# In the gated recurrence, the key products move from GpSimd to VectorE and two orders of issue change

## The chip, the cores and the metric

The kernel runs on one core of one Trainium2 chip. The metric is the device time of one launch in microseconds (us). TensorE multiplies matrices, VectorE (DVE in the rows) and ScalarE (ACT) do elementwise work, GpSimd (POOL) does elementwise work on SBUF only, and SyncE (SP) issues most of the weight transfers.

## The reference, cut to what matters

The reference is three transformer blocks after each other, in float32, for a batch of 1, 256 tokens and 1024 features. The change touches one piece of the first block, the recurrence of its second layer, with 6 heads of 128 key and 128 value features:

```
def hgrn2_chunkwise(q, k, v, log_f):
    ...
    def step(state, inp):
        q_, k_, v_, g_ = inp
        b = jnp.cumsum(g_, axis=2)
        b_last = b[:, :, -1:, :]
        diff = jnp.where(causal, b[:, :, :, None, :] - b[:, :, None, :, :], 0.0)
        decay = jnp.where(causal, jnp.exp(diff), 0.0)
        attn = jnp.einsum('bhtsk,bhsk->bhts', q_[:, :, :, None, :] * decay, k_)
        o = (jnp.einsum('bhts,bhsv->bhtv', attn, v_)
             + jnp.einsum('bhtk,bhkv->bhtv', q_ * jnp.exp(b), state))
        state = (jnp.exp(b_last)[:, :, 0, :, None] * state
                 + jnp.einsum('bhsk,bhsv->bhkv', k_ * jnp.exp(b_last - b), v_))
        return state, o
```

The score of a query at t and a key at s is a sum over features of q, k and a decay that depends on the feature, so it is not one plain product.

## The kernel before

The program is a row of stages with a block of instruction lists for each engine. The stage touched is `hgrn_attention`; ahead of it stands the projection stage "in_b", and behind it `memory_attention_b`, the output projection, the router and the routed experts. Weights come through a ring of slots that SyncE fills as slots come free; the stage touched uses none of them.

The stage has n = 12 rounds. Round m is head h = m // 2 and half t = m % 2 of the 256 tokens (128 tokens each). The decay between two tokens of a half is split at the midpoint of the smallest aligned group that holds both, which gives seven levels (group halves of 64, 32, ..., 1). At each level the query is multiplied by its decay from the midpoint and the key by its decay up to it, and a matmul gives the level's scores. An eighth matmul, without decays, serves the diagonal, and in rounds with t = 1 a ninth gives the scores of the second half's queries against the first half's keys ("cross"). A round consists of:

- `exponents(m)` on TensorE: 4 matmuls of 512 columns (L2929) sum logs of the gates into PSUM banks 0 and 1, for 8 x 128 columns.
- ScalarE's `Exp` of 128x1024 (L2981) writes the decays, in two sets of 8 that alternate by round.
- `decay(m)` on VectorE: the queries times seven levels, 128x896 (L3011), and one 128x128 product for the cross scores (L3014 where t = 0, L3016 where t = 1).
- GpSimd, at the same time: the keys times seven levels, 128x896 (L2997), announced by the semaphore `keys_decayed`.
- the scores on TensorE: 7 products (L2955), the diagonal (L2957) and, where t = 1, cross (L2961), into banks 2 and 3 or 4 and 5 by turns. A float32 matmul is recorded as two instructions, so that a round has 14 + 2 (+ 2).
- `mask(m)` on VectorE: the 128x1024 scores times the masks of the levels, in PSUM (L3024), a copy of the cross scores where t = 1 (L3027), and the sum over the eight levels (L3028).
- per head, `outputs(h)` on TensorE (L2940 to L2942) and a copy to SBUF on ScalarE (`copy_out`, L2974).

The order on each engine is written out by hand. VectorE runs decay(0), then for each m decay(m+1) and mask(m). TensorE runs exponents(0) and (1), then for each m the scores of m, exponents(m+2) and, where t = 0, the outputs of the head before. The products of queries and of keys have two buffers each, which scores(m) sets free for m+2; `decay(m)` therefore waits for `scores_done` of m-2, and the `Exp` of m for the decays of m-2 to be used by VectorE and by GpSimd. On VectorE, L3011, L3014 and L3016 take both inputs from SBUF; so does L2997 on GpSimd. Behind the last scores TensorE runs 16 narrow matmuls of other work (`modulation_columns`, L1514), whose result VectorE takes at the end (L3037).

Of the kernel before, what the change touches and what calls it, by code (L numbers as in the profile page):

```python
# [29 lines left out]
ALU = mybir.AluOpType  # L30
# [3 lines left out]
P = 128  # L34
S = 256
TT = S // P
# [1474 lines left out]
def modulation_columns(k, v, bank, first, end):  # L1511

    for i in range(first, end):
        last = k.nc.tensor.matmul(k.ps[:, bank, i - first:i - first + 1], v.ada_sums[i // 4][:, (i % 4) * P:(i % 4 + 1) * P], k.ones[:, 0:1],  # L1514
                                  start=True, stop=True)
    return last
# [1111 lines left out]
HEADS1 = 6  # L2628
# [268 lines left out]
def hgrn_attention(k, v):  # L2897

    nc = k.nc
    n = HEADS1 * TT
    with stage(k, "hgrn_attention") as st:
        sums_ready, exp_done, decayed = st.sem("sums_ready"), st.sem("exp_done"), st.sem("decayed")
        scores_done, attn_ready = st.sem("scores_done"), st.sem("attn_ready")
        out_ready, out_read, dve_order = st.sem("out_ready"), st.sem("out_read"), st.sem("dve_order")
        ada_summed = st.sem("ada_summed")
        keys_decayed = st.sem("keys_decayed")  # L2910
        levels = v.levels_hi
        log_parts = [x.rearrange("p c n -> p (c n)") for x in v.log_parts]

        def halves(m, x):
            return x[:, (m % 2) * 7:(m % 2) * 7 + 7, :]

        def score_bank(m):
            return 2 + 2 * (m % 2)

        @st.block.tensor  # L2920
        def _(pe):
            def exponents(m):
                h, t = divmod(m, TT)
                if m >= 1:
                    pe.wait_ge(exp_done, m)
                at = t * HEADS1 * P + h * P
                for b in range(2):
                    for i, log in enumerate(log_parts):
                        last = nc.tensor.matmul(k.ps[:, b, :], log[:, at:at + P],  # L2929
                                                levels[:, t * P + b * 512:t * P + (b + 1) * 512], start=i == 0, stop=i == 1)  # L2930
                last.then_inc(sums_ready, 1)

            def outputs(h):
                pe.wait_ge(attn_ready, TT * (h + 1))
                if h >= 1:
                    pe.wait_ge(out_read, h)
                at = (h % 2) * S
                vals = [v.i_tok[:, t, h * P:(h + 1) * P] for t in range(TT)]
                a = v.attn[:, (h % 2) * 3:(h % 2) * 3 + 3, :]
                nc.tensor.matmul(k.ps[:, 7, at:at + P], vals[0], a[:, 0, :], start=True, stop=True)  # L2940
                nc.tensor.matmul(k.ps[:, 7, at + P:at + S], vals[0], a[:, 2, :], start=True, stop=False)
                nc.tensor.matmul(k.ps[:, 7, at + P:at + S], vals[1], a[:, 1, :], start=False,  # L2942
                                 stop=True).then_inc(out_ready, 1)

            exponents(0)
            exponents(1)
            for m in range(n):
                h, t = divmod(m, TT)
                first = score_bank(m)
                pe.wait_ge(decayed, m + 1)  # L2950
                pe.wait_ge(keys_decayed, m + 1)
                if m >= 2:
                    pe.wait_ge(attn_ready, m - 1)
                for lv in range(7):
                    nc.tensor.matmul(k.ps[:, first + lv // 4, (lv % 4) * P:(lv % 4 + 1) * P], halves(m, v.ke)[:, lv, :],  # L2955
                                     halves(m, v.qe)[:, lv, :], start=True, stop=True)
                last = nc.tensor.matmul(k.ps[:, first + 1, 3 * P:4 * P], v.kT[:, h, t * P:(t + 1) * P],  # L2957
                                        v.q[:, h, t * P:(t + 1) * P], start=True, stop=True)
                if t:
                    cross = v.cross[h % 2]  # L2960
                    last = nc.tensor.matmul(k.ps[:, 6, 0:P], cross[:, 0, :], cross[:, 1, :], start=True, stop=True)  # L2961
                last.then_inc(scores_done, 1)
                if m + 2 < n:
                    exponents(m + 2)
                if t == 0 and h:
                    outputs(h - 1)
            modulation_columns(k, v, 0, ADA_EARLY, 24).then_inc(ada_summed, 1)
            outputs(HEADS1 - 1)

        @st.block.scalar  # L2970
        def _(act):
            def copy_out(h):
                act.wait_ge(out_ready, h + 1)
                nc.scalar.activation(v.cat[:, h, :], k.ps[:, 7, (h % 2) * S:(h % 2 + 1) * S], ACT.Copy).then_inc(out_read, 1)  # L2974

            for m in range(n):
                act.wait_ge(sums_ready, m + 1)
                if m >= 2:
                    act.wait_ge(decayed, m - 1)
                    act.wait_ge(keys_decayed, m - 1)  # L2980
                nc.scalar.activation(v.decays[:, (m % 2) * 8:(m % 2) * 8 + 8, :].rearrange("p l t -> p (l t)"),  # L2981
                                     k.ps[:, 0:2, :].rearrange("p b n -> p (b n)"),
                                     ACT.Exp).then_inc(exp_done, 1)
                if m % 2 and m > 2:
                    copy_out((m - 3) // 2)
            copy_out(HEADS1 - 1)

        @st.block.gpsimd
        def _(pool):
            for m in range(n):  # L2990
                h, t = divmod(m, TT)
                pool.wait_ge(exp_done, m + 1)
                if m >= 2:
                    pool.wait_ge(scores_done, m - 1)
                lv = v.decays[:, (m % 2) * 8 + 1 - t:(m % 2) * 8 + 8 - t, :]
                keys = v.kT[:, h:h + 1, t * P:(t + 1) * P]
                nc.gpsimd.tensor_tensor(halves(m, v.ke), lv, keys.broadcast_to([P, 7, P]), ALU.mult).then_inc(keys_decayed, 1)  # L2997

        @st.block.vector
        def _(dve):  # L3000
            o = Order(dve, dve_order)

            def decay(m):
                h, t = divmod(m, TT)
                dve.wait_ge(exp_done, m + 1)
                if m >= 2:
                    dve.wait_ge(scores_done, m - 1)
                e = v.decays[:, (m % 2) * 8:(m % 2) * 8 + 8, :]
                lv = e[:, 1 - t:8 - t, :]
                q1, k1 = (x[:, h:h + 1, t * P:(t + 1) * P] for x in (v.q, v.kT))  # L3010
                nc.vector.tensor_tensor(halves(m, v.qe), lv, q1.broadcast_to([P, 7, P]), ALU.mult)  # L3011
                cross = v.cross[h % 2]
                if t == 0:
                    nc.vector.tensor_tensor(cross[:, 0:1, :], e[:, 0:1, :], k1, ALU.mult).then_inc(decayed, 1)  # L3014
                else:
                    nc.vector.tensor_tensor(cross[:, 1:2, :], e[:, 7:8, :], q1, ALU.mult).then_inc(decayed, 1)  # L3016

            def mask(m):
                h, t = divmod(m, TT)
                dve.wait_ge(scores_done, m + 1)  # L3020
                if h >= 2 and t == 0:
                    dve.wait_ge(out_ready, h - 1)
                scores = k.ps[:, score_bank(m):score_bank(m) + 2, :].rearrange("p b n -> p (b n)")
                o(nc.vector.tensor_tensor(scores, scores, v.level_masks.rearrange("p l t -> p (l t)"), ALU.mult))  # L3024
                a = v.attn[:, (h % 2) * 3:(h % 2) * 3 + 3, :]
                if t:
                    o(nc.vector.tensor_copy(a[:, 2, :], k.ps[:, 6, 0:P]))  # L3027
                nc.vector.tensor_reduce(a[:, t, :], scores.rearrange("p (l t) -> p t l", l=8), AX_X,  # L3028
                                        ALU.add).then_inc(attn_ready, 1)

            decay(0)
            for m in range(n):
                if m + 1 < n:
                    decay(m + 1)
                mask(m)
            dve.wait_ge(ada_summed, 1)
            nc.vector.tensor_tensor(k.c_cols[:, 8 + ADA_EARLY:32], k.ps[:, 0, 0:24 - ADA_EARLY],  # L3037
                                    k.cols[:, COL["shift"] + ADA_EARLY:COL["shift"] + 24], ALU.add)
# [1227 lines left out]
```

## Time and profile before

| | |
|---|---|
| median of 3 runs | 3068.72 us (3068.62 to 3069.05) |
| the profiled execution, its own time | 3070.64 us |
| its span from the first to the last instruction | 3068.9 us |
| TensorE busy (matmul) | 2965.4 us, 97% |
| VectorE busy | 2003.7 us, 65% |
| ScalarE busy | 1523.0 us, 50% |
| GpSimd busy | 44.6 us, 1% |

The busy shares are means over stages with different limits. The stage touched runs from 480 to 539 us of the span, so that the time of the change is to be read there. A line of a timeline is: start, duration, engine, line and operation, output and inputs, count, and in brackets how long the engine was idle before and what released it. PEld rows are TensorE's weight loads; they run beside its matmuls.

### The profile page before, as it was taken

Reading aid. Unit: us, or ns where it says so; the run is one execution under the profiler, and the core shown is the slowest. Engines: PE = TensorE matmul, PEld = TensorE weight load, DVE = VectorE, ACT = ScalarE, POOL = GpSimd, SP = SyncE. Lnnn points to the kernel's source line nnn. Section 1 sums busy time; section 2 is a strip of 40 time slices with the busy share of each in tenths; the row PEclk is TensorE's granted clock in tenths of the full one; section 3 lists DMA queues with packets and bytes.
Section 4 is the critical chain, followed back from the end, with each engine's and each line's share of the span. In section 5 each row is a group of like instructions: output and inputs, shape, how many; then the busy total and the mean of one; then the engine's idle time right before and its main releaser. Section 6 shows DMA issues by size and latency. Waiting matters only on the chain. (4 is left out here: it accounts for less than half of the span.)

```text
span 3068.9 us, 42670 instructions
## 1 busy us (share of the span) xinstructions
PE 2965.4 (97%) x17736; PEld 2601.3 (85%) x17736; DVE 2003.7 (65%) x2220; ACT 1523.0 (50%) x1701; POOL 44.6 (1%) x40
## 2 busy tenths in 40 slices
PE   7999998999999999999999999999999999999998
PEld 6889887788888888977888888898798788996898
DVE  4547648466656555758898896545555656887755
ACT  4543353355545444646777775433434445432453
POOL 0001003000000000000000000000000000000000
PEclk8999999999999999999999999999999999999999
DMA  5338641087657655768999996542444143444142
GB/s 200 132 116 269 233 166 56 20 319 283 237 206 260 219 189 188 242 218 315 355 364 351 356 362 244 183 151 57 145 155 165 42 165 138 168 140 165 62 165 97
DMA packets 197035, 606.09 MB, mean 197 GB/s; under 512 B 19175, under 2 KB 58473, under 8 KB 153578
## 3 DMA queue, kind: packets, MB, share of 16 engines
q1 hardware_dynamic: 191802, 587.50, 53.8%
q0 software_dynamic: 3456, 12.58, 1.3%
q10 hardware_dynamic: 1584, 3.26, 0.3%
q8 instruction: 141, 2.31, 0.3%
q14 instruction: 52, 0.43, 0.0%
HBM read 602.26 MB, written 1.05 MB: 197 GB/s over the span
## 5 line engine op out<-in xcount | busy, mean ns | idle before, releaser
L2366 DVE TENSOR_TENSOR w_lo<-ring,w_hi 128x2048 fp32r<-128x2048 f32 x304 | 695.9, 2291 | 272.1 <-ACT w_hi L2190 267.8
L358 DVE TENSOR_TENSOR w_lo<-ring,w_hi 128x2048 fp32r<-128x2048 f32 (+2 forms) x209 | 469.3, 2247 | 470.1 <-ACT w_hi L349 459.8
L2190 ACT ACTIVATE w_hi<-ring 128x2048 fp32r<-128x2048 f32 x304 | 581.3, 1916 | 321.2 <-PE ps L2052 147.1
L349 ACT ACTIVATE w_hi<-ring 128x2048 fp32r<-128x2048 f32 (+2 forms) x209 | 392.7, 1879 | 622.2 <-PE ps L471 461.1
L471 PE MATMUL ps<-h_hi,w_hi 128*128 128x256 f32 x1616 | 405.2, 288 | 8.0 <-PEq L171 4.5
L471 PE MATMUL ps<-h_lo,w_hi 128*128 128x256 f32 x1616 | 400.2, 284 | 0.0
L471 PEld LDWEIGHTS ps<-h_hi,w_hi 128*128 128x128 f32 x1616 | 312.2, 193 | 12.5 <-issue 8.0
L471 PEld LDWEIGHTS ps<-h_lo,w_hi 128*128 128x128 f32 x1616 | 312.5, 193 | 0.3
L471 PE MATMUL ps<-h_hi,w_lo 128*128 128x256 f32 x1616 | 228.8, 285 | 0.9 <-DVE w_lo L358 0.9
L2046 PE MATMUL ps<-w_hi,h_hi 128*128 128x512 f32 x560 | 222.0, 396 | 2.0 <-DVE arena L2419 1.7
L2046 PE MATMUL ps<-w_hi,h_lo 128*128 128x512 f32 x560 | 218.5, 390 | 0.0
L471 PEld LDWEIGHTS ps<-h_hi,w_lo 128*128 128x128 f32 x1616 | 210.3, 194 | 1.5 <-DVE w_lo L358 1.5
L2052 PE MATMUL ps<-w_lo,h_hi 128*128 128x512 f32 x560 | 143.2, 390 | 0.0
L599 PE MATMUL ps<-ident 128*128 128x128 f32 x926 | 115.0, 285 | 12.7 <-DMA ident<-const_ident 8.9
L2046 PEld LDWEIGHTS ps<-w_hi,h_hi 128*128 128x128 f32 x560 | 105.2, 188 | 25.2 <-issue 2.8
L2052 PEld LDWEIGHTS ps<-w_lo,h_hi 128*128 128x128 f32 x560 | 105.1, 188 | 22.2
L599 PEld LDWEIGHTS ps<-ident 128*128 128x128 f32 x926 | 108.8, 147 | 17.6 <-DMA ident<-const_ident 8.9
L2046 PEld LDWEIGHTS ps<-w_hi,h_lo 128*128 128x128 f32 x560 | 105.3, 188 | 20.9
L3628 DVE SCALAR_TENSOR_TENSOR arena<-arena,cols 128x256 f32<-128x256 f32 x288 | 119.7, 477 | 1.5
L1592 PE MATMUL ps<-h_hi,w_hi 128*128 128x256 f32 x352 | 100.1, 284 | 0.0
L1592 PE MATMUL ps<-h_lo,w_hi 128*128 128x256 f32 x352 | 99.6, 283 | 0.0
L1592 PE MATMUL ps<-h_hi,w_lo 128*128 128x256 f32 x352 | 99.6, 283 | 0.0
(582 smaller groups left out, 5682.3 us busy)
## 6 DMA issues: line engine op xcount, KB each, us to landing
ring<-in_moe_w_gate_up SPq DMA_DIRECT2D x224, 1024.0 KB, 5.4
ring<-in_moe_w_down SPq DMA_DIRECT2D x112, 1024.0 KB, 5.3
ring<-in_w_in SPq DMA_DIRECT2D x58, 1024.0 KB, 6.5
ring<-in_w_in_even SPq DMA_DIRECT2D x30, 1024.0 KB, 6.9
ring<-in_dense_w_gate_up SPq DMA_DIRECT2D x22, 1024.0 KB, 8.0
ring<-in_w_in_odd SPq DMA_DIRECT2D x16, 1024.0 KB, 7.1
arena<-in_w_ada POOLq DMA_DIRECT2D x24, 512.0 KB, 4.9
ring<-in_b_w_in SPq DMA_DIRECT2D x12, 1024.0 KB, 7.0
```

Source lines behind the costliest of these rows:

```text
L349: k.nc.scalar.activation(self.part(k.w_hi, b, m), src, ACT.Copy).then_inc(k.hi_ready, 1)
L358: k.nc.vector.tensor_tensor(self.part(k.w_lo, b, m), src, self.part(k.w_hi, b, m).bitcast(F32), ALU.subtract).then_inc(k.lo_ready, 1)
L471: last = nc.tensor.matmul(out, lhs, rhs, start=(opens and n == 0 and c == 0 and i == 0), stop=(closes and n == len(rounds) - 1 and c == nk - 1
L599: k.nc.tensor.transpose(k.ps[:, bank, 0:P], k.ident[:, :], k.ident[:, :])
L1592: last = nc.tensor.matmul(k.ps[:, 2 * (c % 2) + h, f * S:(f + 1) * S], w[:, kk, f * P:(f + 1) * P], src[:, kk, :], start=(kk == 0 and i == 0),
L2046: nc.tensor.matmul(k.ps[:, u % 3, :], xs[:, 4 * h + kk, t * P:(t + 1) * P], w_hi[:, kk, :], start=(h == 0 and kk == 0 and i == 0), stop=False)
L2052: last = nc.tensor.matmul(k.ps[:, u % 3, :], x_hi[:, 4 * h + kk, t * P:(t + 1) * P], w_lo[:, kk, :], start=False, stop=(h == 1 and kk == 3))
L2190: nc.scalar.activation(high(g, h), raw(g, h), ACT.Copy).then_inc(k.hi_ready, 1)
L2366: nc.vector.tensor_tensor(low(g, h), raw(g, h), high(g, h).bitcast(F32), ALU.subtract).then_inc(k.lo_ready, 1)
L3628: ins = engine.scalar_tensor_tensor(out[:, c, :], src, w, out[:, c, :], ALU.mult, ALU.add)
```

## The change

VectorE multiplies the keys too, right behind the queries; GpSimd's list and its semaphore are gone. VectorE runs decay(0) and decay(1), and then for each m mask(m) before decay(m+2), where it ran decay(m+1) before mask(m). TensorE issues exponents(m+2) ahead of the scores of m and no longer behind them, and a head's outputs behind the scores of the next head's second half and no longer of its first half. ScalarE's copies of the outputs follow one head later.

```diff
@@ tensor
                 first = score_bank(m)
+                if m + 2 < n:
+                    exponents(m + 2)
                 pe.wait_ge(decayed, m + 1)
-                pe.wait_ge(keys_decayed, m + 1)
...
                 last.then_inc(scores_done, 1)
-                if m + 2 < n:
-                    exponents(m + 2)
-                if t == 0 and h:
+                if t and h:
                     outputs(h - 1)
@@ scalar
                 if m >= 2:
                     act.wait_ge(decayed, m - 1)
-                    act.wait_ge(keys_decayed, m - 1)
...
-                if m % 2 and m > 2:
-                    copy_out((m - 3) // 2)
+                if m % 2 and m > 4:
+                    copy_out((m - 5) // 2)
+            copy_out(HEADS1 - 2)
             copy_out(HEADS1 - 1)
-        @st.block.gpsimd
-        def _(pool):
-            for m in range(n):
-                h, t = divmod(m, TT)
-                pool.wait_ge(exp_done, m + 1)
-                if m >= 2:
-                    pool.wait_ge(scores_done, m - 1)
-                lv = v.decays[:, (m % 2) * 8 + 1 - t:(m % 2) * 8 + 8 - t, :]
-                keys = v.kT[:, h:h + 1, t * P:(t + 1) * P]
-                nc.gpsimd.tensor_tensor(halves(m, v.ke), lv, keys.broadcast_to([P, 7, P]), ALU.mult).then_inc(keys_decayed, 1)
@@ vector
                 nc.vector.tensor_tensor(halves(m, v.qe), lv, q1.broadcast_to([P, 7, P]), ALU.mult)
+                nc.vector.tensor_tensor(halves(m, v.ke), lv, k1.broadcast_to([P, 7, P]), ALU.mult)
...
             decay(0)
+            decay(1)
             for m in range(n):
-                if m + 1 < n:
-                    decay(m + 1)
                 mask(m)
+                if m + 2 < n:
+                    decay(m + 2)
```

## Rows read from the trace of the kernel before

**Rows 1.** The page: transfers of the core in 40 slices of 76.7 us each
```profile
GB/s 200 132 116 269 233 166 56 20 319 283 237 206 260 219 189 188 242 218 315 355 364 351 356 362 244 183 151 57 145 155 165 42 165 138 168 140 165 62 165 97
```

**Rows 2.** Windows: busy us of each engine (count), granted TensorE clock, DMA share, GB/s
```profile
core 0: us, PE busy (x) PEld busy (x) DVE busy (x) ACT busy (x) POOL busy (x), PEclk, DMA share, GB/s
480.35:537.43 57.08, 44.28 (x298) 38.04 (x298) 53.94 (x55) 15.04 (x18) 26.91 (x12) 0.97 0.01 2
```

**Rows 3.** Groups by line, 480 to 541: busy us, mean ns, idle before it
```profile
L3011 DVE TENSOR_TENSOR xn<-arena 128x896 f32<-128x896 f32 x12 | 18.3, 1525 | 4.6 <-ACT arena L2981 4.6
...
L3014 DVE TENSOR_TENSOR xn<-arena 128x128 f32<-128x128 f32 x3 | 2.7, 914 | 0.0
L3014 DVE TENSOR_TENSOR arena<-arena 128x128 f32<-128x128 f32 x3 | 2.7, 906 | 0.0
```

**Rows 4.** Timeline, one head's two rounds, VectorE and GpSimd
```profile
505.82 1.08 DVE L3011 TENSOR_TENSOR xn<-arena 128x896 f32<-128x896 f32 x1
...
506.82 0.28 DVE L3016 TENSOR_TENSOR arena<-arena 128x128 f32<-128x128 f32 x1
...
507.02 1.22 DVE L3024 TENSOR_TENSOR ps<-ps,arena 128x1024 f32<-128x1024 f32 x1
...
508.28 1.22 DVE L3028 TENSOR_REDUCE arena<-ps 128x128 f32<-128x1024 f32 x1
508.31 2.10 POOL L2997 TENSOR_TENSOR arena<-arena 128x896 f32<-128x896 f32 x1 [3.10 <-ACT arena L2981]
...
509.42 1.94 DVE L3011 TENSOR_TENSOR xn<-arena 128x896 f32<-128x896 f32 x1
...
511.48 1.22 DVE L3024 TENSOR_TENSOR ps<-ps,arena 128x1024 f32<-128x1024 f32 x1
...
512.74 0.29 DVE L3027 COPY arena<-ps 128x128 f32<-128x128 f32 x1
513.06 1.22 DVE L3028 TENSOR_REDUCE arena<-ps 128x128 f32<-128x1024 f32 x1
...
514.20 1.08 DVE L3011 TENSOR_TENSOR xn<-arena 128x896 f32<-128x896 f32 x1
```

**Rows 5.** Timeline, the same head, TensorE (starts of its groups)
```profile
503.23 1.83 PE L2955 MATMUL ps<-xn,arena 128*128 128x128 f32 x14 [1.25 <-DVE arena L3014]
...
505.04 0.48 PE L2929 MATMUL ps<-levels_hi,log_hi 128*128 128x512 f32 x1
...
505.82 0.40 PE L2929 MATMUL ps<-levels_hi,log_lo 128*128 128x512 f32 x1
...
506.06 0.39 PE L2940 MATMUL ps<-arena 128*128 128x128 f32 x2
...
506.51 0.39 PE L2942 MATMUL ps<-arena 128*128 128x128 f32 x2
...
507.16 1.83 PE L2955 MATMUL ps<-xn,arena 128*128 128x128 f32 x14 [0.26 <-DVE arena L3016]
...
509.19 0.48 PE L2929 MATMUL ps<-levels_hi,log_hi 128*128 128x512 f32 x1
```

**Rows 6.** Timeline, start of the stage
```profile
482.70 1.09 DVE L3011 TENSOR_TENSOR xn<-arena 128x896 f32<-128x896 f32 x1 [4.39 <-ACT arena L2981]
...
483.95 1.02 ACT L2981 ACTIVATE arena<-ps 128x1024 f32<-128x1024 f32 x1 [1.29 <-PE ps L2929]
485.79 2.96 DVE L3011 TENSOR_TENSOR xn<-arena 128x896 f32<-128x896 f32 x1
...
488.93 1.23 DVE L3024 TENSOR_TENSOR ps<-ps,arena 128x1024 f32<-128x1024 f32 x1
```

**Rows 7.** Windows, columns as in rows 2: the clock at the start
```profile
489.00:490.00 1.00, 1.00 (x4) 0.71 (x4) 1.00 (x1) 0.00 (x0) 0.00 (x0) 0.50 0.00 0
```

**Rows 8.** Timeline, end of the stage
```profile
536.21 1.22 DVE L3028 TENSOR_REDUCE arena<-ps 128x128 f32<-128x1024 f32 x1
...
537.48 0.30 PEld L2940 LDWEIGHTS ps<-arena 128*128 128x128 f32 x2 [1.31 <-DVE arena L3028]
```

More of the change, by code:

```diff
@@ L2909, in hgrn_attention @@
         ada_summed = st.sem("ada_summed")
-        keys_decayed = st.sem("keys_decayed")
         levels = v.levels_hi
```

## The prediction, on record before the changed kernel was seen

> **What bounds the kernel now.** I read the whole page first and then only the 57 us of the stage. The windows of the stage show VectorE busy 53.94 of 57.08 us, TensorE 44.28, GpSimd 26.91 and ScalarE 15.04 [rows 2]. That alone proves nothing, so the next view is the timeline of one head [rows 4]: VectorE's instructions stand end to start from 505.82 to 514.20, 8.38 us, and no row shows a wait on another engine. TensorE's rows do show waits on VectorE's small product, 1.25 and 0.26 us ahead of the scores [rows 5]. So in the steady rounds VectorE sets the pace, and all that its list gains or loses moves the end of the stage.
>
> The reader is to see one more thing in [rows 4]. The same product L3011 takes 1.08 us at 505.82, when GpSimd is idle, and 1.94 us at 509.42, when GpSimd's product runs from 508.31 to 510.41. The difference, 0.86 us, is nearly the time from 509.42 to the end of GpSimd's (0.99 us): VectorE's two-input product stands still until GpSimd's is through. The mask at 511.48, which has one input in PSUM, is not lengthened, nor is the reduction. The groups by line give the total [rows 3]: L3011 is busy 18.3 us in 12, where 12 x 1.08 would be 13.0, so 5.3 us are standstill; L3014 takes 2.7 + 2.7 us in 6, where 6 x 0.28 (the length of its sister L3016 in [rows 4]) is 1.7, so 3.7 more. Together 9.0 us of VectorE's 54 are lost to GpSimd.
>
> **The change part by part.** *Steady head.* I take starts to starts in [rows 4]: the product of queries 1.00 (505.82 to 506.82), the small product 0.20, the mask 1.26, the reduction 1.14 (508.28 to 509.42), and with t = 1 the copy 0.32. A decay is then 1.20 and a mask 2.40 or 2.72. Before, a head takes 1.20 + 2.40 + 1.20 + 2.72 + 0.86 of standstill = 8.38, the measured period. After, each decay has another product, of the same shape and type, with two SBUF inputs as the first. The trace has none of keys on VectorE; the nearest row is the first product, 1.00 to its successor, and I take that. A head is then 2 x 2.20 + 2.40 + 2.72 = 9.52 us, if VectorE never waits: 1.14 us more. The lower bound for the added product is its neighbour's 1.00, since operands, shape and type are equal; the upper is its whole duration, 1.09 [rows 6].
>
> This is where a rule can be weighed. In [rows 4] the product at 505.82 lasts 1.08 us, but its successor starts 1.00 after it. The Trainium skill (VectorE: DVE Perf Modes, Terms) says that VectorE drains its pipeline behind every operation, and that the next can't issue before. By that rule 12 products would cost 12 x 1.08 = 13.0 us; by the rows they cost 12.0, so the rule makes the sum 1.0 us dearer. The successor in the rows is of another size and output, so I keep that 1.0 in the range.
>
> *Does VectorE wait in the new order?* Call D(m) the end of decay(m). Behind it VectorE has mask(m-1) and decay(m+1), 4.60 or 4.92 us, before mask(m) needs the scores of m. TensorE starts these at D(m). From [rows 5]: scores with t = 0 take 1.81 (503.23 to 505.04), with t = 1 2.03 (507.16 to 509.19), exponents 1.18 (505.04 to the end of the last, 506.22), outputs 0.84 (506.06 to 506.90). So the scores are there some 2.3 us after D(m), half of what is allowed. The Exp of m+2 (1.02 us [rows 6]) may start at D(m), its sums being ready since the round before; decay(m+2) asks for it over 7 us later. exponents(m+2) now stands ahead of scores(m) in TensorE's order and could hold it up, waiting for the Exp of m+1. But that runs right behind D(m-1), beside the scores of m-1, and is over 3 us ahead of D(m). Outputs wait for masks one round older than before, so they hold nothing back. TensorE has per head 1.81 + 2.03 + 2 x 1.18 + 0.84 = 7.04 of 9.52 us: 2.48 us of slack, in which the moved exponents, outputs and ScalarE's copies lie at no cost. If that slack went, each us of TensorE's would count in full. The second wait on ScalarE and GpSimd's two waits cost nothing now and nothing when gone.
>
> *Start.* Before, the first decay starts at 482.70 and the first mask at 488.93 [rows 6]. In between stand two decays (2.40 us) and the rest is standstill behind GpSimd. After: decay(0) from 482.70 to 484.98; the Exp of 1 ends at 484.97; decay(1) follows, to 487.3. exponents(2) waits for that Exp, 485.0 to 486.0, and holds up scores(0), which without it could start at 485.0: they end at 486.0 + 2.06 = 488.1. VectorE thus waits 0.85 us, and mask(0) starts at 488.1, 0.8 us sooner than before. If TensorE is at the lower of its two levels there, as it is before at 489 [rows 7], the scores end about a us later; that bounds this term.
>
> *End.* decay(11), mask(10), mask(11), the narrow matmuls and the last outputs stand in the old order. New between the last scores and those is outputs(4), 0.84 us. Before, TensorE waits 1.23 us and more at 537.48 for the last reduction of 536.21 [rows 8], so this is hidden.
>
> *Sum.* VectorE's list from 482.70 on: 12 decays x 2.20 = 26.4; six masks of 2.40 and six of 2.72 = 30.7; the wait of 0.85 at the start; about 0.15 at the end, for the last reduction's full 1.22 and the short wait for scores(11). That is 58.1 us, to 540.8. Before, it ran until 536.21 + 1.22 = 537.43. The stage ends 3.4 us later. Checked the other way: + 12.0 of products, - 9.0 of standstill, + 0.85 - 0.3 of waits gives about 3.5. I take 3.5.
>
> *Behind the stage.* Each of the following stages begins with work on what the one before leaves. The core moved 56 and 20 GB/s in the slices 460 to 537 and 537 to 614 us [rows 1], which is a ring that is full and waits; then 319. No transfer that binds later is running here that the 3.5 us could hide behind. They pass to the end. The profiled execution goes from 3070.64 to 3074.1; it lies 1.92 above the median of the runs, so the time is 3068.72 + 3.5 = **3072.2 us**, 0.11% more. A measurement of this kernel tells from no change what is over about 0.2%, 6.1 us: I forecast no difference of that size.
>
> **The rivals.** (a) *VectorE bound, as summed*: 3072.2, with its own bounds 3071.5 (a warm start, nothing else) to 3073.7 (+1.0 by whole durations, +0.5 for small waits). Chance 0.70.
>
> (b) *The clock moves elsewhere.* TensorE sits at the lower level here and there after idle stretches, at 489 for one [rows 7]; a later or earlier end of this stage changes which matmuls are hit, at the stage's start and in the small attention behind it. The price is a us or two, up or down: 3070.2 to 3075. Chance 0.13.
>
> (c) *TensorE becomes the bound: slower.* It has 7.04 us of work in 9.52, a smaller share than its 7.04 in 8.38 now, with one idle stretch of about 1.9 us per head behind the t = 0 rounds. Before, a standstill of TensorE of 2 us at the start, while VectorE was stuck, was followed by the 1.2 GHz level of [rows 7]. At that level throughout, a head is 14.1 us instead of 9.52, and five heads cost 22.8 us: 3095. It decides from a mean granted clock below 7.04/9.52 = 0.74 on, and the whole goes over 0.2% when the clock stays below 0.70. Against it: before, the mean over the stage was 0.97 [rows 2], and one short visit to the lower level costs less than the 2.48 us of slack. Chance 0.07.
>
> (d) *The added product is cheap, faster.* The standstill removed is 9.0 us in 12 products. If the key product took under 0.71 us the change would gain, and at 0.20 us it would gain the 6.1 us that can be told. It would need the second product to run much faster than the equal first one, of which no row shows a sign. It gives at best 3060. Chance 0.03. That the change doesn't do what it says, and that standstill stays although GpSimd has no product left, has no agent: its only products in the stage are the ones removed.
>
> (e) *Absorbed*: a later stage waits for transfers that run ahead in the meantime. 3068.7. Against it speak [rows 1]. Chance 0.07.
>
> **Numbers.** The likeliest is (a), 3072.2. For 8 in 10 the range takes in (a) and most of (b): 3070.0 to 3075.5; left out are (c), (d) and (e). Slower by over 0.2% (above 3074.9) is (c) and a piece of (b): 0.10. Faster by over 0.2% (below 3062.6) is (d) and what I can't see: 0.04. Within 0.2%: 0.86.
>
> **What would show it.** After, L3011 should stand at 1.08 to 1.09 us in all 12, the key product the same, L3014 at 0.28; VectorE's rows should be without a wait from the second mask on; a head's period should be 9.52 us, the first mask near 488.1 and the last reduction's end near 540.8. TensorE's scores should wait about 2 and 0.7 us per head for VectorE. The prediction is wrong if VectorE's mask rows show waits on TensorE in each round, if the granted clock of the stage falls under 0.74, if the period differs from 9.52, or if the stages behind don't keep their lengths.

## The result, and the profile after

The changed kernel takes 3076.63 us (median of 20 runs, 3070.09 to 3080.4); the kernel before, run beside it, 3069.07 us (20 runs, 3066.02 to 3074.2). The ratio is 1.0022, with a 95% interval from 1.0015 to 1.0028: about 7 us slower, where 3.5 were forecast. The first three runs of before had agreed to 0.4 us; over 20 runs both kernels spread by 8 to 10 us.

The stage itself came out as summed. Its start, in the timeline of after:

```profile
482.65 1.09 DVE L2998 TENSOR_TENSOR xn<-arena 128x896 f32<-128x896 f32 x1 [4.39 <-ACT arena L2978]
...
483.66 1.08 DVE L2999 TENSOR_TENSOR arena<-arena 128x896 f32<-128x896 f32 x1
...
488.00 1.23 DVE L3012 TENSOR_TENSOR ps<-ps,arena 128x1024 f32<-128x1024 f32 x1 [0.74 <-PE ps L2957]
```

L2998 is the product of queries, L2999 the new one of keys, L3012 the mask. The first mask starts at 488.00 (forecast 488.1, before 488.93 [rows 6]) after a wait of 0.74 us for the scores (forecast 0.85). A steady head, VectorE alone:

```profile
497.54 1.22 DVE L3012 TENSOR_TENSOR ps<-ps,arena 128x1024 f32<-128x1024 f32 x1
...
498.80 1.22 DVE L3016 TENSOR_REDUCE arena<-ps 128x128 f32<-128x1024 f32 x1
...
499.94 1.08 DVE L2998 TENSOR_TENSOR xn<-arena 128x896 f32<-128x896 f32 x1
...
500.94 1.09 DVE L2999 TENSOR_TENSOR arena<-arena 128x896 f32<-128x896 f32 x1
...
501.94 0.28 DVE L3002 TENSOR_TENSOR arena<-arena 128x128 f32<-128x128 f32 x1
502.14 1.23 DVE L3012 TENSOR_TENSOR ps<-ps,arena 128x1024 f32<-128x1024 f32 x1
...
507.07 1.22 DVE L3012 TENSOR_TENSOR ps<-ps,arena 128x1024 f32<-128x1024 f32 x1
```

From 497.54 to 507.07 a head takes 9.53 us (forecast 9.52, before 8.38 [rows 4]), with no wait. The added product costs 1.00 us from start to start, like its neighbour. The groups by line show all standstill gone [rows 3]: both products are busy 13.0 us in 12.

```profile
L2999 DVE TENSOR_TENSOR arena<-arena 128x896 f32<-128x896 f32 x12 | 13.0, 1084 | 0.0
L2998 DVE TENSOR_TENSOR xn<-arena 128x896 f32<-128x896 f32 x12 | 13.0, 1083 | 4.4 <-ACT arena L2978 4.4
```

The end of the stage, in the timeline again:

```profile
539.71 1.22 DVE L3016 TENSOR_REDUCE arena<-ps 128x128 f32<-128x1024 f32 x1
```

It ends at 540.93 (forecast 540.8, before 537.43 [rows 8]): 3.5 us later. The spans differ by more, 3075.6 against 3068.9, 6.7 us. So 3.2 us arise behind the stage. They are found by laying the same instructions of both traces side by side. One of the routed experts, TensorE, before:

```profile
1199.15 1.91 PE L2025 MATMUL ps<-picked_both,w_lo 128*128 128x170 f32 x16
1202.58 2.80 PE L2020 MATMUL ps<-picked_both,w_hi 128*128 128x340 f32 x16 [1.51 <-DVE arena L2406]
1205.21 1.92 PE L2025 MATMUL ps<-picked_both,w_lo 128*128 128x170 f32 x16
```

and after:

```profile
1202.63 1.91 PE L2025 MATMUL ps<-picked_both,w_lo 128*128 128x170 f32 x16
1206.06 4.16 PE L2020 MATMUL ps<-picked_both,w_hi 128*128 128x340 f32 x16 [1.51 <-DVE arena L2406]
...
1210.01 2.11 PE L2025 MATMUL ps<-picked_both,w_lo 128*128 128x170 f32 x16
```

Up to 1206.06 the two agree to the hundredth, 3.48 us apart, the idle 1.51 us among it. Then the same 16 matmuls last 4.16 us instead of 2.80. The window of after says why (PEclk is the third number from the end):

```profile
1207.50:1208.50 1.00, 1.00 (x5) 1.00 (x5) 1.00 (x1) 0.06 (x1) 0.00 (x0) 0.50 0.99 418
```

TensorE is at the lower of its levels, 1.2 GHz; before, no window of these 10 us is below 1.00. When L2025 follows, the kernels are 4.80 us apart, and at the L2020 after it (1206.97 and 1211.96) 4.99. The second place is the start of the third block. Before:

```profile
2062.71 5.38 PE L3424 MATMUL ps<-arena 128*128 128x256 f32 x16 [2.70 <-PEq L171]
2067.93 3.62 PE L3438 MATMUL ps<-xn,arena 128*128 128x256 f32 x16
```

and after:

```profile
2067.78 6.75 PE L3413 MATMUL ps<-arena 128*128 128x256 f32 x16 [2.71 <-PEq L171]
2074.37 3.62 PE L3427 MATMUL ps<-xn,arena 128*128 128x256 f32 x16
```

Both idle 2.7 us, both then run at the lower clock, but after for longer: the distance goes from 5.07 to 6.44 us. The windows that hold these matmuls give a mean granted clock of 0.91 before (2060 to 2080) and 0.84 after (2065 to 2086). So the difference of the spans is 3.5 us in the stage, 1.5 near 1206, 1.4 near 2068, and 0.3 in the rest. Such a stretch at the lower clock is called a visit below.

### The profile page after: what moved, and what is told of

Same layout as the page of the kernel before. It is cut to its first block and busy times, and to the rows that moved or that the text cites. A ratio compares the mean times of both kernels' runs of the same rounds, so it can differ in the third digit from the quotient of the medians.

```text
span 3075.6 us, 42656 instructions
## 1 busy us (share of the span) xinstructions
PE 2968.8 (97%) x17736; PEld 2605.0 (85%) x17736; DVE 2006.5 (65%) x2232; ACT 1524.1 (50%) x1701; POOL 17.7 (1%) x28
```

## The experiments

Theory A: the time behind the stage depends on when the stage ends, since the clock of TensorE falls, or doesn't, after the same idle stretch. Theory B: the 3.2 us are made in or right behind the changed stage. Theory C: they belong to the changed kernel whatever its timing. "Shown by a trace" below refers to one profiled execution of each kernel; the ratios are against before, run beside it.

**before_again**: no edit.

> The kernel before, unchanged, timed against itself: it tells how far two kernels with the same instructions come out apart here, and gives a second trace. Both theories expect a ratio of 1.000 within about 0.001. If the lower-clock visits of TensorE behind the stage (at 1204 to 1210 and 2063 to 2074 us in the trace of after) come and go from one execution to the next, this trace should show other visits than the first trace of before; if they are tied to the program's timing, the same ones.

3069.47 us, ratio 0.9998 (0.9989 to 1.0007). Its trace has other visits to the lower clock than the first of before: from 2364 to 2372 its mean clock is 0.79, where the first has 1.00 from 2362 to 2370. The spans are 3069.1 and 3068.9. A kernel's visits to the lower clock do change from one execution to the next.

**after_again**: no edit.

> The changed kernel, unchanged, for a second trace and a second timing. The stage itself should again end 3.5 us later than before's (last reduction's end near 540.9), since its rows repeat exactly what was summed. Theory A (clock behind the stage): the 3.2 us beyond that are made in stages behind, where TensorE is at its lower clock a few us more; they should differ in place and size from the first trace, between 0 and about 6 us. Theory B (the change makes them itself, in its own stage or the one right behind): the drift should be complete by 600 us.

3077.61 us, ratio 1.0023 (1.0013 to 1.0032). The trace repeats the first one nearly in full: the stage ends at 540.96, and the visits near 1207 and 2067 are there again. Against the first part of this expectation they did not differ; but the drift was not complete by 600 us, so B fell. Of its 11 runs two took 3070.3 and 3070.5 us at a mean granted clock of 0.988, the other nine 3077.0 to 3079.7 at 0.985. One kernel has both times, and the clock goes with them. That alone speaks against C: the changed kernel does not pay the 3.2 us in every run.

Each run lists its mean clock, so the kernels can be compared where it is equal (all runs of before and of after, medians in us):

| mean granted clock | before (runs) | after (runs) | difference |
|---|---|---|---|
| 0.985 | 3073.57 (5) | 3077.72 (16) | 4.2 |
| 0.986 | 3072.16 (28) | 3076.18 (6) | 4.0 |
| 0.987 | 3069.96 (49) | 3073.29 (4) | 3.3 |
| 0.988 | 3067.36 (22) | 3070.26 (3) | 2.9 |

Besides these, after has two runs at 0.984 (median 3079.58) and none at 0.989, and before has none at 0.984 and one at 0.989. At equal clock the change costs 2.9 to 4.2 us, which lies around the stage's 3.5. The rest is that after sits more often in the upper rows. The comparison is a rough one: a step of the table is 1.4 to 3 us, and a visit in a place where TensorE has slack lowers the mean and costs no time. In its trace after has such visits in the stage itself, at a mean of 0.94 where before has 0.97 [rows 2]. That is about 0.0006 of the mean clock, an estimate from these two rows, or some 1.3 us at before's 6.2 us for 0.003. So the table shows that the clock goes with the time; it doesn't measure the 3.5 us.

**delay_three**: before, and a reduction done twice in three rounds.

```diff
+                if m in (4, 6, 8):
+                    o(nc.vector.tensor_reduce(a[:, t, :], scores.rearrange("p (l t) -> p t l", l=8), AX_X, ALU.add))
                 nc.vector.tensor_reduce(a[:, t, :], scores.rearrange("p (l t) -> p t l", l=8), AX_X,
```

> Before, with the reduction over levels done twice in rounds 4, 6 and 8 (same result): only a delay of 3 x 1.14 = 3.4 us on VectorE, nothing else of the change. Theory A: whatever delays the rest of the program by 3.4 us costs what the change costs, 6 to 8 us in the timed runs. Theory B: the delay costs 3.4 us and no more, ratio 1.0011.

3079.83 us (5 runs), ratio 1.0037 (1.0023 to 1.0051). It tells A and B apart badly, since it was no pure delay. The timeline of VectorE, then of GpSimd:

```profile
522.38 2.25 DVE L3011 TENSOR_TENSOR xn<-arena 128x896 f32<-128x896 f32 x1
524.55 2.15 DVE L3014 TENSOR_TENSOR arena<-arena 128x128 f32<-128x128 f32 x1
```
```profile
521.59 2.09 POOL L2997 TENSOR_TENSOR arena<-arena 128x896 f32<-128x896 f32 x1 [6.87 <-ACT arena L2981]
524.25 2.31 POOL L2997 TENSOR_TENSOR arena<-arena 128x896 f32<-128x896 f32 x1 [0.56 <-ACT arena L2981]
```

A later reduction pushed VectorE's next products onto GpSimd's, where the small product of 0.28 us took 2.15. From its first product to its last reduction the stage took 8.2 us more than before's, not 3.4. What it does show is how much the steady rounds of before owed to a favourable interlock of the two engines.

**keys_old_order**: the key products on VectorE, all orders as before.

```diff
                 nc.vector.tensor_tensor(halves(m, v.qe), lv, q1.broadcast_to([P, 7, P]), ALU.mult)
+                nc.vector.tensor_tensor(halves(m, v.ke), lv, k1.broadcast_to([P, 7, P]), ALU.mult)
```

> Only the key products moved to VectorE, with all orders of issue as before. VectorE then has the scores of m ready 2.06 to 2.3 us after decay(m), where decay(m+1) gives 2.20 us of cover: a wait of about 0.1 us in six rounds. The stage should end 3.5 + 0.6 = about 4 us later than before's, so the reordering is worth under 1 us. A rival, in which the reordering matters: a head takes over 10 us in place of 9.53, and the stage ends more than 6 us later.

3072.57 us, ratio 1.0014 (1.0005 to 1.0023). The first mask follows decay(1) without a wait:

```profile
486.99 0.28 DVE L3003 TENSOR_TENSOR arena<-arena 128x128 f32<-128x128 f32 x1
487.19 1.23 DVE L3011 TENSOR_TENSOR ps<-ps,arena 128x1024 f32<-128x1024 f32 x1
```

That is 0.81 us sooner than in after, and later rounds show no wait either: the last reduction ends at 540.12, 2.7 us later than before's, where about 4 were forecast. So with the keys on VectorE the new orders of issue are worth less than nothing: they cost the 0.8 us for which exponents(2) holds up the first scores. The median lies 5.0 us below that of after_again, run beside it, and not 0.8. The intervals of the two overlap, but the traces differ in the same way: behind the 1.51 us of idleness the 16 matmuls of L2020 take 2.81 us here, at full clock, and start 2.1 us sooner than in after.

**order_alone**: the new orders, keys on GpSimd as in before. The diff is against after.

```diff
+        @st.block.gpsimd
+        def _(pool):
+            for m in range(n):
+                h, t = divmod(m, TT)
+                pool.wait_ge(exp_done, m + 1)
+                if m >= 2:
+                    pool.wait_ge(scores_done, m - 1)
...
-                nc.vector.tensor_tensor(halves(m, v.ke), lv, k1.broadcast_to([P, 7, P]), ALU.mult)
```

> Only the orders of issue of the change, the keys on GpSimd as before, started as soon as the Exp is done. The Exp of m+2 is released at the end of decay(m), so GpSimd's product begins about 1.07 us into mask(m-1) of 2.40 or 2.72 us and runs 2.10: it reaches 0.5 to 0.8 us into the next decay. Standstill of 0.5 to 0.8 us in each round instead of 0.86 in every second: a head of about 8.7 us, the stage at 538 to 539, the time 3070 to 3072. Rival: the reorder alone removes most standstill and gains by 3 us or more.

3082.13 us (6 runs), ratio 1.0033 (1.0021 to 1.0046). My forecast missed: GpSimd was let go not by the Exp but by the scores, later than I had put it, and so met the next decay in full. VectorE, then GpSimd:

```profile
505.48 1.08 DVE L3012 TENSOR_TENSOR xn<-arena 128x896 f32<-128x896 f32 x1
...
506.47 2.18 DVE L3015 TENSOR_TENSOR arena<-arena 128x128 f32<-128x128 f32 x1
```
```profile
505.63 2.87 POOL L2998 TENSOR_TENSOR arena<-arena 128x896 f32<-128x896 f32 x1 [2.63 <-PE ps L2963]
```

In six of the twelve rounds the small product stands still for 1.9 us, and three times the product of queries takes 2.65 to 2.97 us. The stage takes 7.3 us more than before's.

**gpsimd_timed**: order_alone with one more wait on GpSimd. The diff is against order_alone.

```diff
                 if m >= 2:
                     pool.wait_ge(scores_done, m - 1)
+                    pool.wait_ge(decayed, m)
```

> The changed orders of issue, but the keys stay on GpSimd, which starts on those of m only when VectorE is through with decay(m-1): it then works under mask(m-2), which has an input in PSUM and was never lengthened. VectorE's list is 1.20 + 2.40 + 1.20 + 2.72 = 7.52 us a head without standstill, against 8.38 before and 9.53 after; GpSimd's 2.10 us fit into a mask of 2.40 or 2.72. TensorE has 7.04 of 7.52 us. Expected: the stage ends 4 to 7 us sooner than before's 537.43, median 3062 to 3066. Rival: TensorE becomes the bound or waits for keys, and a head stays at about 8.4 us, no gain.

3064.78 us, ratio 0.9985 (0.9976 to 0.9994): faster than before. VectorE, then GpSimd:

```profile
502.77 1.08 DVE L3013 TENSOR_TENSOR xn<-arena 128x896 f32<-128x896 f32 x1
503.77 0.28 DVE L3018 TENSOR_TENSOR arena<-arena 128x128 f32<-128x128 f32 x1
503.97 1.22 DVE L3026 TENSOR_TENSOR ps<-ps,arena 128x1024 f32<-128x1024 f32 x1
505.23 1.22 DVE L3030 TENSOR_REDUCE arena<-ps 128x128 f32<-128x1024 f32 x1
506.37 1.08 DVE L3013 TENSOR_TENSOR xn<-arena 128x896 f32<-128x896 f32 x1
...
510.30 1.08 DVE L3013 TENSOR_TENSOR xn<-arena 128x896 f32<-128x896 f32 x1
```
```profile
504.22 2.09 POOL L2999 TENSOR_TENSOR arena<-arena 128x896 f32<-128x896 f32 x1 [1.83 <-DVE arena L3018]
508.17 2.09 POOL L2999 TENSOR_TENSOR arena<-arena 128x896 f32<-128x896 f32 x1 [1.86 <-DVE xn L3016]
```

GpSimd's 2.09 us from 504.22 end at 506.31, just ahead of VectorE's product at 506.37. A head takes 7.53 us (502.77 to 510.30; forecast 7.52). The wait for L1514 at the end puts VectorE's last instruction of the stage at 532.97, where before has it at 537.35. The standstill is gone in the steady rounds only: in the first two decays VectorE's products still take 2.18 and 2.98 us, and the first mask starts at 488.93 as before. The one wait was not tried with the old orders of issue, so what each of the two is worth is open.

**gpsimd_timed_2**: the same kernel in another comparison.

> The version with GpSimd's products held under VectorE's masks, unchanged, in another comparison, to see whether its gain holds: 3063 to 3067, ratio 0.998 to 0.999. If the gain of the first timing came only from where the stages behind happened to start, it may be gone; its stage alone is 4.4 us shorter.

3064.18 us, ratio 0.9978 (0.9969 to 0.9987). The gain holds.

**after_shift_1** and **after_shift_2**: the changed kernel with the reduction of one or two rounds done twice. There is no GpSimd work here that a delay could collide with.

```diff
+                if m in (4,):
+                    o(nc.vector.tensor_reduce(a[:, t, :], scores.rearrange("p (l t) -> p t l", l=8), AX_X, ALU.add))
```

> The changed kernel with one reduction done twice (m = 4, same result): its stage ends 1.26 us later and nothing else differs. Theory A (the visits to the lower clock behind the stage hang on when its end falls): the time beyond the delay should change, and the visits at 1207 and 2067 to 2074 move, come or go; the total may well not rise by 1.26 and may fall. Theory C (the 3.3 us beyond the stage belong to the changed kernel whatever its timing): 3077 + 1.3 = 3078.4 with the same visits.

3074.02 us, ratio 1.0016 (1.0007 to 1.0025), with more work than after and 2.6 us below its median. A had said it could fall, C asked for 3078.4, and ten of the 11 runs lie below that. The interval of the ratio overlaps those of after (1.0015 to 1.0028) and after_again (1.0013 to 1.0032), so that the timings alone don't show it to be faster than after. The trace shows where it loses less:

```profile
1208.37 4.25 PE L2020 MATMUL ps<-picked_both,w_hi 128*128 128x340 f32 x16 [1.51 <-DVE arena L2406]
...
2069.99 3.69 PE L3415 MATMUL ps<-arena 128*128 128x256 f32 x16 [2.71 <-PEq L171]
```

The visit near 1208 is still there, but behind the same 2.71 us of idleness the 16 matmuls take 3.69 us, at full clock, against 5.38 in before and 6.75 in after. In its own stage it was no better off than asked: from the first product to the end of the last reduction it takes 60.5 us, where after takes 58.3, 2.2 us more and not 1.26, since a fall of the clock held up its last scores.

> As the run before, with two reductions done twice (m = 4 and 8): the stage ends 2.52 us later. Theory A: again another set of visits behind the stage, total anywhere from 3074 to 3082. Theory C: 3079.7, with the visits of the changed kernel.

3078.78 us (8 runs), ratio 1.0030 (1.0020 to 1.0041). The one more reduction, of 1.26 us, raised the median by 4.8 us over after_shift_1, run beside it. The stage takes 1.8 us of that (62.4 us from the first product to the end of the last reduction, for 60.5), since its last mask waits 1.54 us for scores at the lower clock. This one time lies near the 3079.7 that C asked for; the time of after_shift_1 does not lie near C's.

**pe_delay_15** and **pe_delay_8**: before, with extra matmuls at the stage's start.

```diff
+                for _ in range(15 if m == 0 else 0):
+                    nc.tensor.matmul(k.ps[:, 0, :], log_parts[0][:, at:at + P], levels[:, 0:512], start=True, stop=True)
                 for b in range(2):
```

> Before, with nothing of the change: one matmul of exponents(0) is issued 15 times more at the start of the stage (512 columns, 0.23 us apart, overwritten by the real ones), so the whole stage and all behind it start 3.5 us later, with TensorE busy meanwhile. Theory A (the time of what stands behind depends on when it starts): it costs what the change costs, about 7 us or 3076, and the visit to the lower clock near 1207 appears. Theory C (only the changed kernel pays more than its stage): 3.5 us, 3073.5, and no visit near 1207.

3072.14 us, ratio 1.0008 (0.9999 to 1.0017). A in its strong form, that any delay of 3.5 us costs 7, is refuted: it cost 2.1, and there was no visit near 1207 (granted clock 1.00 from 1202 to 1212). The last reduction of the stage ended at 541.02, as late as in after. A part of the delay was given back at once, in the attention behind the stage: in the 25 us from the end of the stage on, the mean clock was 0.86, where before has 0.80. C came nearer, with 3073.5.

> As the run before with 8 matmuls more, a delay of 1.8 us. Theory A: another alignment, so another set of visits behind the stage and a time that is not halfway between before and the run before; anywhere from 3069 to 3077. Theory C: 1.8 us, 3071.9.

3072.39 us, ratio 1.0006 (0.9997 to 1.0015): half the added matmuls, the same time. The trace shows why that is no surprise. The first product starts 1.9 us later than before's, but then a visit (mean clock 0.62 from 486 to 490) holds up the first scores, and VectorE waits for them where before doesn't:

```profile
491.63 1.23 DVE L3026 TENSOR_TENSOR ps<-ps,arena 128x1024 f32<-128x1024 f32 x1 [0.79 <-PE ps L2959]
```

The last reduction ends at 540.20, 2.8 us later than before's, against 3.6 in pe_delay_15. The spans of the two are 3070.7 and 3070.8, and medians of +2.3 and +2.1 us are not told apart by their intervals.

**gpsimd_timed_pe8**: gpsimd_timed with the 8 matmuls.

> The same version with 8 matmuls more at its start, a delay of 1.8 us as in the run of that size on before. If each kernel's time were its own work alone, 1.8 us more than the version without them. Theory A: within about 4 us of that, either way, depending on the visits to the lower clock in the stages behind, which should be others than without the delay.

3067.84 us, ratio 0.9993 (0.9984 to 1.0002). 3.1 to 3.7 us above the version without them for 1.8 us of delay; its trace has a mean clock of 0.83 from 1195 to 1205 and 1.00 from 2050 to 2062, where gpsimd_timed has 1.00 and 0.72. So the visit to the lower clock at these matmuls is not the changed kernel's own, as C has it:

```profile
1199.04 4.30 PE L2020 MATMUL ps<-picked_both,w_hi 128*128 128x340 f32 x16 [1.51 <-DVE arena L2406]
```

## Why the prediction was wrong

**Right, term by term.** VectorE set the pace before and after. 9.0 us of standstill were there and are gone. The key product costs 1.00 us start to start. The Trainium skill (VectorE: DVE Perf Modes, Terms) says that the next operation can't issue before the pipeline is empty. By that rule each product would cost its whole 1.08 us, which did not come true, so here the measurement decides against it. Scores, Exp and outputs lay at no cost; the start came 0.9 us sooner (forecast 0.8) with a wait of 0.74 us; the end was hidden. 3.4 to 3.5 us summed, 3.5 measured. That a mask is not lengthened by GpSimd the prediction read from the mask at 511.48 [rows 4]. GpSimd's product that ran beside it in before stands in no row there:

```profile
511.49 2.08 POOL L2997 TENSOR_TENSOR arena<-arena 128x896 f32<-128x896 f32 x1 [1.08 <-ACT arena L2981]
```

**The step that failed** is "Behind the stage": "They pass to the end." I took everything behind the stage as a rigid block, priced its clock at "a us or two, up or down" with a chance of 0.13 (rival b), and set the upper end at 3075.5 on that. In both traces of after the block was 3.2 to 3.3 us longer than in before; in the first of them 2.9 us of it are visits to the lower clock near 1207 and 2067, behind idle stretches of 1.51 and 2.7 us that both kernels have. Rival (b) had named the mechanism and mis-sized it; of the prediction's own signs of being wrong, "if the stages behind don't keep their lengths" is the one that came true. The three runs of before, within 0.4 us of each other, had also led me to take the kernel for steadier than it is. By the 8 us over which 20 runs of before spread, the range should have allowed some 4 us of clock either way on top of the stage's sum.

**Rival (c)**, TensorE as the bound through a fallen clock in the stage, did not happen, though the clock fell twice there. The window of the stage:

```profile
480.30:540.93 60.63, 45.04 (x298) 39.33 (x298) 56.90 (x67) 15.50 (x18) 0.00 (x0) 0.94 0.01 1
```

The mean is 0.94 (before 0.97 [rows 2]), above the 0.74 that it would have needed. During one visit the scores at 507.21 took 3.33 us instead of 1.83, and VectorE's next mask still started on time, at 511.68, 4.61 us after the last. The slack of 2.48 us per head took it, as argued.

**What is shown and what is not.** Shown: the stage's 3.5 us; that nearly all the rest of the 6.7 of the profiled executions is TensorE at its lower clock in two places; that this changes without a change in the work there, since the same 16 matmuls behind the same 2.71 us of idleness took 3.69 us in after_shift_1 and 6.75 in after, and one kernel ran in 3070 and in 3078 us. Not settled: why the changed kernel's runs gather at the unfavourable end, 18 of 31 at 0.985 or 0.984, where before has 5 of 105. The 14 traces can be put in order by the start of the L2020 matmuls that follow the 1.51 us of idleness, which is the same in all:

| start, us | traces | visit |
|---|---|---|
| 1194.13, 1196.21 | gpsimd_timed, gpsimd_timed_2 | no |
| 1199.04 | gpsimd_timed_pe8 | yes |
| 1202.57 to 1204.59 | before, before_again, keys_old_order, pe_delay_8, pe_delay_15 | no |
| 1206.06 to 1211.84 | after, after_again, after_shift_1 and _2, order_alone, delay_three | yes |

The answer changes three times along the order, and after's place is in the last row. That fits a dependence on the moment and not on the change, which is A; it is an order found in 14 single executions and doesn't prove one. A trace of an execution of after at 3070 us was not had, and would show which visits it lacks. That A's forecast for pe_delay_15 failed says that the cost can't be forecast from the size of the delay alone.

The Trainium skill (TensorE: Matmul & The Clock Gate, Part 1) says that the number of matmuls that run at the lower clock when a kernel starts differs between runs of one kernel. Here it is the visits further on that differ between executions: before alone ranges from a mean clock of 0.985 to 0.989, over 9.7 us.

## What to carry to other kernels

A small change in one stage of a long kernel moves everything behind it, and each idle stretch that TensorE has there may then be followed by the lower clock or not: compare many runs, compare at equal mean clock, and lay equal instructions of two traces side by side to see where the distance grows. Where VectorE bounds a stage and GpSimd's products make it stand still, moving them over trades the standstill for their whole cost; in the new orders of issue, holding GpSimd back by one wait, so that it works under VectorE's PSUM operations, removed the standstill of the steady rounds and kept the help (9.53, 8.38 and 7.53 us a head for after, before and that version). Before an order of issue is made "one round ahead", check that what moves ahead doesn't hold up the first round.

## What the runs showed of the hardware that was not expected

The exclusive standstill works both ways and is all or nothing: a product of 0.28 us took 2.15 to 2.18 us behind one of GpSimd's, and GpSimd's product of 2.09 us took 2.87 where it started beside one of VectorE's (order_alone, 505.63). The Trainium skill (SBUF — State Buffer, Who interferes with whom) says that a VectorE instruction with two SBUF inputs and a GpSimd one that reads SBUF exclude each other, the second waiting for the first to end. The traces agree, and show how a few tenths of a us in GpSimd's start decide: with the same products, the stage took 7.3 us more (order_alone) or 4.4 us less (gpsimd_timed) than before's.

The same 16 matmuls behind the same 2.7 us of idleness took 3.69, 5.38 and 6.75 us in three kernels (after_shift_1, before, after) that differ only some 1,500 us earlier.
